# Stick-breaking cumulated sums in two fp32r passes, with the second group's scores moved ahead

## The diff under test

The logarithms of a group (`sticks`) are split into a high part, a copy by ScalarE into fp32r, and a low part, a subtraction by VectorE. The constants of the sums are copied once into fp32r, in place. Each fp32 matmul of the sums becomes two fp32r matmuls, one for each part. TensorE does the scores of the second group ahead of the sums of the first. ScalarE does the second group's softplus ahead of the remaining splits; VectorE does the low remainder of `U_OUT + 2` behind the second group's mask instead of ahead of the first group's penalty.

```diff
+        stick_hi = [place(f"stick_hi{g}", [P, TT, GW], F32R, at_g) for g, at_g in enumerate((left_at + 4224, z0 + 8448))]
+        stick_lo = [place(f"stick_lo{g}", [P, TT, GW], F32R, at_g) for g, at_g in enumerate((tail_at, z0))]
+        sum_rules = place("sum_rules", [P, 5 * P], F32R, cst_at + 4 * C_MIXER)
...
             def cumulate(g):
 
-                pe.wait_ge(stick_ready, g + 1)
+                pe.wait_ge(stick_lo_done, g + 1)
+                if g == 0:
+                    pe.wait_ge(rules_ready, 1)
...
                     for n, (j, c) in enumerate(parts):
-                        mm = pe.matmul(ps[:, 4 * g + i, 0:GW], cst[:, c:c + P], sticks[g][:, j, :], start=False,
+                        rule = sum_rules[:, c - C_MIXER:c - C_MIXER + P]
+                        pe.matmul(ps[:, 4 * g + i, 0:GW], rule, stick_hi[g][:, j, :], start=False, stop=False,
+                                  skip_group_check=True)
+                        mm = pe.matmul(ps[:, 4 * g + i, 0:GW], rule, stick_lo[g][:, j, :], start=False,
                                        stop=n == len(parts) - 1, skip_group_check=True)
                 mm.then_inc(cum_done, 1)
...
             values(3, 1)
-            cumulate(0)
 
             pe.wait_ge(vsb_act, 2)
             pe.wait_ge(vsb_dve, 2)
             scores(1)
+            cumulate(0)
...
+            act.wait_ge(consts_in, 32)
+            act.activation(sum_rules[:], cst[:, C_MIXER:C_MIXER + 5 * P], ACT.Copy).then_inc(rules_ready, 1)
             act.preload_act_table_set("natural_log_exp_and_others")
...
+            def stick_high(g):
+                act.wait_ge(stick_ready, g + 1)
+                act.activation(stick_hi[g][:], sticks[g][:], ACT.Copy).then_inc(stick_hi_done, 1)
...
             softplus(0)
             split_hi(U_OUT + 1)
+            stick_high(0)
+            softplus(1)
             split_hi(U_OUT + 2)
             weights(0)
-            softplus(1)
+            stick_high(1)
             split_hi(U_OUT + 3)
             split_hi(U_FFN2)
             weights(1)
...
+            def stick_low(g):
+                dve.wait_ge(stick_hi_done, g + 1)
+                dve.tensor_tensor(stick_lo[g][:], sticks[g][:], stick_hi[g][:], ALU.subtract).then_inc(stick_lo_done, 1)
...
             stick(0)
             values_copy(3)
             split_lo(U_OUT + 1)
-            split_lo(U_OUT + 2)
+            stick_low(0)
             log_weights(0)
             stick(1)
+            split_lo(U_OUT + 2)
+            stick_low(1)
             split_lo(U_OUT + 3)
             split_lo(U_FFN2)
             log_weights(1)
```

More of the change, by code:

```diff
@@ L356, in build_trunk @@
         stick_ready = sem("stick_ready")
+        stick_hi_done = sem("stick_hi_done")
+        stick_lo_done = sem("stick_lo_done")
+        rules_ready = sem("rules_ready")
         cum_done = sem("cum_done")
```

## The program it belongs to

```python
def stick_breaking_attention(q, k, v):
    ...
        z = jnp.einsum('bqhd,bkhd->bhqk', qb, k, preferred_element_type=jnp.float32) * scale
        past = key_pos[None, :] < q_pos[:, None]
        log_beta = jax.nn.log_sigmoid(z)
        log_not = jnp.where(past, log_beta - z, 0.0)
        later = lax.cumsum(log_not, axis=3, reverse=True) - log_not
        w = jnp.where(past, jnp.exp(log_beta + later), 0.0)
        return jnp.einsum('bhqk,bkhd->bqhd', w.astype(v.dtype), v)
...
def reference(x, ...):
    for layer in range(DEPTH):
        f1 = swiglu(x, ...)
        x = layer_norm(DEEPNORM_ALPHA * x + 0.5 * f1, ...)
        if layer % 2 == 0:
            m = attention_group_mixer(x, ...)
        else:
            m = short_conv_mixer(x, ...)
        x = layer_norm(DEEPNORM_ALPHA * x + m, ...)
        f2 = swiglu(x, ...)
        x = layer_norm(DEEPNORM_ALPHA * x + 0.5 * f2, ...)
```

## Baseline

| | before |
|---|---|
| time, median of 3 runs | 883.21 us (882.89 to 884.1) |
| the profiled execution's own time | 882.82 us |
| its span, slowest core (core 7) | 881.0 us |
| PE busy | 839.9 us (95%) |
| DVE busy | 453.0 us (51%) |
| ACT busy | 335.9 us (38%) |
| granted TensorE clock, by core | 0.989 to 0.998 |
| DMA rate over the span | 206 GB/s |

### Its profile

The page is one execution under the profiler, slowest core; times in us unless marked ns, Lnnn a source line. Parts: engine busy times, 40 slices in busy tenths (PEclk is TensorE's granted clock), DMA queues, the critical chain, the costliest instruction groups (busy, mean ns, idle before and its releaser), DMA issues.

```text
span 881.0 us, 9545 instructions; the slowest of 8 cores (876.7 to 881.0 us)
## 1 busy us (share of the span) xinstructions
PE 839.9 (95%) x4100; PEld 608.3 (69%) x4100; DVE 453.0 (51%) x427; ACT 335.9 (38%) x319; POOL 33.3 (4%) x36
## 2 busy tenths in 40 slices
PE   3999999999999999997999999999999999999984
PEld 3788888888888888884877877555565556657541
DVE  3322233222222333389657356888888888853113
ACT  3322222222222222214646263777757776620000
POOL 1000000000000000024200000000000000000000
PEclk9999999999999999999999999999999999999999
DMA  8722222222222222453543569999999999999992
GB/s 265 245 90 90 92 93 96 95 96 96 96 95 96 96 96 83 110 183 119 183 153 119 175 208 337 330 344 344 341 319 347 346 343 337 329 338 336 340 340 97
DMA packets 26841, 181.47 MB, mean 206 GB/s; under 512 B 3292, under 2 KB 3420, under 8 KB 6576
## 3 DMA queue, kind: packets, MB, share of 16 engines
q1 hardware_dynamic: 25504, 176.82, 58.6%
q0 software_dynamic: 1296, 4.05, 1.8%
HBM read 180.60 MB, written 0.26 MB: 205 GB/s over the span
## 4 chain that ended last, share of the span: by engine, by line
PE 80%; issue 9%; DVE 5%; ACT 2%; DMA 2%; POOL 1%; SPq 0%; POOLq 0%; DVEq 0%; ACTq 0%
PE ps L466 25%; PE ps L467 25%; PE ps L468 25%; DMA xn<-x_tokens 2%; DVE w_lo L1342 2%; PE ps L824 1%; PE ps L477 1%; POOL rstd L1753 1%; DVE stats L1383 1%; PE ps L716 1%; PE ps L892 1%; DVE xn L1380 1%; DVE xn L1398 1%; POOL w_lo L1761 1%; PE ps L739 0%
## 5 line engine op out<-in xcount | busy, mean ns | idle before, releaser
L1342 DVE TENSOR_TENSOR w_lo<-raw,w_hi 128x2048 fp32r<-128x2048 f32 (+1 forms) x57 | 130.5, 2290 | 128.6 <-ACT w_hi L1062 128.4
L466 PE MATMUL ps<-xT_hi,w_hi 128*128 128x512 f32 x384 | 154.1, 401 | 3.9 <-DVE w_lo L1415 3.0
L467 PE MATMUL ps<-xT_lo,w_hi 128*128 128x512 f32 x384 | 152.7, 398 | 0.0
L468 PE MATMUL ps<-xT_hi,w_lo 128*128 128x512 f32 x384 | 152.6, 397 | 0.0
L1062 ACT ACTIVATE w_hi<-raw 128x2048 fp32r<-128x2048 f32 (+1 forms) x57 | 106.4, 1866 | 115.3 <-PE ps L468 111.7
L1342 DVE TENSOR_TENSOR w_lo<-raw_more,w_hi 128x2048 fp32r<-128x2048 f32 x41 | 93.9, 2291 | 13.9 <-ACT w_hi L1062 13.9
L466 PE MATMUL ps<-w_hi,xo_hi 128*66 128x512 f32 x224 | 89.1, 398 | 0.0
L466 PEld LDWEIGHTS ps<-xT_hi,w_hi 128*128 128x128 f32 x384 | 72.7, 189 | 22.9 <-issue 3.9
L467 PE MATMUL ps<-w_lo,xo_hi 128*66 128x512 f32 x224 | 88.4, 395 | 0.0
L468 PE MATMUL ps<-w_hi,xo_lo 128*66 128x512 f32 x224 | 88.0, 393 | 0.0
L467 PEld LDWEIGHTS ps<-xT_lo,w_hi 128*128 128x128 f32 x384 | 72.7, 189 | 18.1 <-issue 0.5
(11 more groups left out here) (194 smaller groups left out, 1052.9 us busy)
## 6 DMA issues: line engine op xcount, KB each, us to landing
raw<-stream SPq DMA_DIRECT2D x57, 1024.0 KB, 7.0
raw_more<-stream SPq DMA_DIRECT2D x56, 1024.0 KB, 18.8
raw_block<-stream SPq DMA_DIRECT2D x39, 1024.0 KB, 18.1
raw_freed<-stream SPq DMA_DIRECT2D x6, 1024.0 KB, 33.2
raw<-stream SPq DMA_DIRECT2D x6, 768.0 KB, 4.8
xn<-x_tokens SPq DMA_DIRECT2D x4, 512.0 KB, 10.2
raw_block<-stream SPq DMA_DIRECT2D x2, 576.0 KB, 15.0
raw<-stream SPq DMA_DIRECT2D x2, 512.0 KB, 15.0
```

The source lines that it names most:

```text
L466: pe.matmul(dst, left[0], right[0], start=first, stop=False, **more)
L467: pe.matmul(dst, left[0], right[1], start=False, stop=False, **more)
L468: return pe.matmul(dst, left[1], right[0], start=False, stop=last, **more)
L1342: dve.tensor_tensor(w_lo[u % SLOTS][:, cut], raw[RAW_SLOT[u]][:, cut], w_hi[u % SLOTS][:, cut], ALU.subtract).then_inc(w_lo_done, 1)
```

## Measured

About level: a run takes 0.28% more time than it did.

The changed kernel took 886.78 us (median of 20 runs) against 883.83 us for the kernel before (20 runs as well): ratio 1.0028, 95% interval 1.0017 to 1.0040, or about 2.5 us slower.

The account below looks back on a forecast made before the run. The prediction took the weight-stream transfers to bound the kernel from the mixer to the end. It summed 883.2 us plus 3 for the empty queue, less little, to 886.0 us, range 882.5 to 888.3.

Parts of the forecast that it names:

- the transfers and not TensorE set the end: From the mixer to the end, the kernel waits for transfers, with share 1.00 at 338 GB/s.
- the last two thirds: The part of the kernel whose weight stream has already started when TensorE works through the mixer.
- the load would be issued about 13.9 us behind the three ahead of it: In the mixer, the third output unit's remainder ends about 526.2, not 517.62; the three loads before it issue from 512.34.
- the queue would run dry near 524 us: In the mixer, three loads of 3.1 MB run dry near 524; the next bytes come near 528.
- the charge of 2 to 4: Cost charged for the empty queue in the mixer, in us, allowing for the stream's slow start.
- the 26 fp32r passes of a group need about 3.1 us in place of 6.05: In the mixer, 26 new passes at about 0.12 us each, some 3.1 us for a group's sums.
- most of what TensorE saves in the mixer comes back later as a wait for a transfer: TensorE saves 6 us over both groups in the mixer, mostly returned later as a wait for a transfer.
- 1.5 us earlier and not 0.9: In the mixer, the second group's weights come only about 0.9 us earlier.
- a loss of 3.8 us for 3: The 3 us added to the kernel's time for the empty queue in the mixer.
- a gain of 1.3 us for next to nothing: The "little" taken off the kernel's time for the faster mixer.

## Looking back

### Why the prediction was right

The kernel got slower by 2.5 us (ratio 1.0028) because the stream of weights, which sets the end of the kernel, stood still for some 4 us in the mixer (3.3 to 5.5 us by core). The change put the remainder of the third output unit behind the second group's mask on VectorE. That remainder frees the buffer of the next load, and the loads are issued in order: the next load went out 13.7 us behind the three ahead of it where it had been 5.3, and two more behind it were late with it. With that one unit's split put back early and the rest of the change kept, the kernel took 0.9985 of the time of before (0.9972 to 0.9998), so the late split costs 0.43%, 3.8 us (2.3 to 5.3, from ratios of two sessions). With the kernel before left as it was and only that load held back, to 14.7 us behind the three, it took 1.0051 of its time (1.0036 to 1.0066); held to 20.8 us, 1.0106 (1.0086 to 1.0126).

The forecast was 886.0 us, 2.8 us over before. Its steps, one by one:

- That the transfers and not TensorE set the end: right. The share stays at 1.00 near 338 GB/s, and TensorE's waits for blocks behind the mixer grew from 5.6 to 7.5 us (mean of the eight cores) while its busy time on the slowest core shrank by 3.8 us. A pause of the stream without any other change made the kernel slower, as told above. The stretch that the stream paces is the last two fifths of the kernel (338 to 343 GB/s from 560 to 800 us), not the last two thirds that the forecast named; its sum does not rest on that.
- That the load would be issued about 13.9 us behind the three ahead of it, by adding up the VectorE operations now ahead of the remainder: right, 13.7 us in the trace.
- That the queue would run dry near 524 us, some 11 us behind the issue of the three loads, move again near 528, and cost 2 to 4 us: right, with the size at its upper end. The queue ran dry 9.0 to 12.5 us behind the three loads, depending on the core. On core 7, from whose trace the forecast was made, it stood from 524.5 to 528.3 us. The cost of 3.8 us lies within the charge of 2 to 4, above its middle.
- That the 26 fp32r passes of a group need about 3.1 us in place of 6.05: close. They start 0.12 us apart and take 3.4 us.
- That most of what TensorE saves in the mixer comes back later as a wait for a transfer, so that little reaches the end: right in the main, with the gain put a little too low. The passes of the two groups take 5.3 us less, and without the pause the kernel is 1.3 us faster than before (0.2 to 2.5). The second group's log weights free the next buffer 20.5 us behind the three loads where it was 22.0 before (core 6), 1.5 us earlier and not 0.9. The later loads of the mixer wait for its last steps, so an earlier end of the mixer may well help the stream, too; that was only argued and not tried.

Both sizes came out larger than forecast, a loss of 3.8 us for 3 and a gain of 1.3 us for next to nothing, and the two nearly cancel: 2.5 us where 2.8 was forecast. Each is known to about 1.2 to 1.5 us only, so the mechanism is what the runs confirm, and that the sum comes within 0.3 us is in part luck.

### What to carry to other kernels

When work on an engine is reordered, ask for each operation that moves back which buffer it frees, which load waits for that buffer, and which loads stand behind it in the queue. A side task put into a gap must not only leave the main chain alone; here the remainder of one unit, 2.3 us on VectorE, which had room for it in a wait, was put behind the chain, and the pause that followed cost more than the faster sums gained. Count the megabytes in flight at that moment: here three loads of 1 MB lasted 9 to 12.5 us from their issue. The next load must be out early enough for its own first bytes, which came 0.8 to 2.5 us behind the issue, to follow on.

### What the runs showed of the hardware

The rate that a core gets depends on what another core does. Windows of the kernel before, cores 0 and 1 in the same stretch, in which both stream:

```profile
515.00:520.00 5.00, 5.00 (x32) 4.38 (x31) 2.87 (x2) 0.95 (x1) 0.00 (x0) 1.00 0.98 277
```

```profile
515.00:520.00 5.00, 5.00 (x32) 4.33 (x31) 2.82 (x2) 1.00 (x2) 0.00 (x0) 1.00 0.97 279
```

And of the changed kernel, in an execution in which core 1 issued its loads 5 us behind core 0, cores 0, 1 and 2:

```profile
515.00:520.00 5.00, 3.45 (x26) 3.24 (x26) 1.46 (x2) 4.29 (x4) 0.00 (x0) 1.00 1.00 418
```

```profile
515.00:520.00 5.00, 3.58 (x23) 2.80 (x21) 4.96 (x5) 2.48 (x3) 0.00 (x0) 1.00 0.19 64
```

```profile
515.00:520.00 5.00, 3.45 (x26) 3.24 (x26) 1.46 (x2) 4.61 (x4) 0.00 (x0) 1.00 0.95 275
```

With core 1 almost silent at 64 GB/s, core 0 moves 418 GB/s where it had 277; core 2, whose own stretch is as full and whose neighbour core 3 moves 316 GB/s, stays at 275. So it is one particular neighbour that counts, and the share, 1.00 or near it at 277 and at 418 GB/s, does not tell the rate. A run of the kernel before in which one load was held back shows the pairs: from 515.5 to 517.5 us, when cores 3, 4 and 7 had not begun to load, cores 2, 5 and 6 moved 434, 418 and 422 GB/s, while cores 0 and 1, both loading, moved 311 and 352.

The Trainium skill, "HBM Reference", section "Specifications (TRN2)", says that the two cores of a memory domain share its bandwidth, about 425 GB/s for one alone and about 358 GB/s each for both. The trace agrees in kind, with 418 GB/s for one, and 340 or 341 on every core from 560 to 800 us of the kernel before, where all stream; that is some 5% under the page's figure for both.

It would also explain why a pause costs a little less than its length: where two neighbours do not pause at the same moment, the other one goes faster meanwhile. In the changed kernel core 6 moved 401 GB/s from 527 to 528 us, in which core 7 moved nothing. How much of a pause comes back in this way was not measured.
